# Query weight tiles loaded ahead of x turned in an eight-core transformer layer

## The diff under test

The four transfers of x turned are issued behind the first four query weight tiles and no longer ahead of them. The gate rows stand behind query unit 7 on TensorE, the squares of x turned behind the high parts of units 6 to 9 on ScalarE, and their sums behind the low parts of units 7, 8 and 9 on VectorE. What comes of them (`sum_x`, `x_mean`, the turned gate logits, the softplus, the decay) and the folding of the first query chunk stand one to seven units later. The masks keep their place, ahead of tile 4, and the number of bytes and of instructions is the same.

```diff
--- before.py
+++ after.py
@@ -67,6 +67,8 @@
 LAG = 6
 LAST = 4
 AHEAD = 3
+
+Q_FIRST = 4
 
 
 
@@ -250,10 +252,11 @@
         def _(sp):
             sp.dma_start(cols_sb[:], cols).then_inc(cols_in, 16)
             sp.dma_start(flat(res[:, :, :]), x_own).then_inc(own_in, 16)
-            for j in range(HELD):
-                sp.dma_start(raw[:, j, :], x_turned[j]).then_inc(xT_in[j], 16)
             for n in range(TILES):
-                if n == HELD:
+                if n == Q_FIRST:
+                    for j in range(HELD):
+                        sp.dma_start(raw[:, j, :], x_turned[j]).then_inc(xT_in[j], 16)
+                if n == Q_FIRST:
                     sp.dma_start(masks_sb[:], masks).then_inc(masks_in, 16)
                 if n == V0 // 2 + 2:
                     for q in range(HELD):
@@ -437,8 +440,6 @@
                 square(0, c)
             for c in range(CHUNKS):
                 take_h(0, c)
-            for j in range(HELD):
-                square_xT(j)
 
 
             def softplus():
@@ -452,16 +453,18 @@
 
             for i in range(ND):
                 hi(Q0 + i)
-                if i == 2:
+                if 6 <= i < 6 + HELD:
+                    square_xT(i - 6)
+                if i == 10:
                     act.wait_ge(gate_done, 1)
                     nc.scalar.activation(halves[0:H, :], ps[0:H, GATE, :], ACT.Copy).then_inc(gate_taken, 1)
-                if i == 10:
+                if i == 14:
                     softplus()
                 if i == 11:
                     take_q(0)
                 if i == 13:
                     take_qT(0)
-                if i == 14:
+                if i == 15:
                     act.wait_ge(gate_v, 5)
                     nc.scalar.activation(decay_hi.rearrange("p j m -> p (j m)"), squares, ACT.Copy).then_inc(decay_h, 1)
             for i in range(BUFS - 1):
@@ -661,7 +664,9 @@
 
 
             sums = [(0, t * PER_CHUNK, PER_CHUNK) for t in range(1, HELD)] + [(0, 2, 2), (0, 1, 1)]
-            for j, (to, at, n) in enumerate(sums):
+
+            def sum_squares_xT(j):
+                to, at, n = sums[j]
                 dve.wait_ge(xT_squared, min(j + 2, HELD))
                 if j:
                     dve.wait_ge(squares_added, j)
@@ -706,15 +711,20 @@
 
             for i in range(ND):
                 lo(Q0 + i)
-                if i == 4:
+                if 7 <= i < 9:
+                    sum_squares_xT(i - 7)
+                if i == 9:
+                    for j in range(2, HELD + 1):
+                        sum_squares_xT(j)
+                if i == 11:
                     dve.wait_ge(x_summed, 1)
                     nc.vector.tensor_scalar(x_mean[:], ps[:, X_SUM, 0:NS], 1.0 / D, RMS_EPS, ALU.mult,
                                             ALU.add).then_inc(x_mean_ready, 1)
                 if i == 8:
                     norm_mean(0, NORM)
-                if i == 9:
+                if i == 12:
                     gate_logits()
-                if i == 12:
+                if i == 14:
                     log_gates()
                 if i == 13:
                     take_qT(0)
@@ -876,13 +886,14 @@
 
             pe.wait_ge(const_set, 8)
             pe.wait_ge(gate_v, 1)
-            for t in range(HELD):
-                pe.wait_ge(xT_in[t], 16)
-                for k in range(t * PER_CHUNK, (t + 1) * PER_CHUNK):
-                    ins = nc.tensor.matmul(ps[0:H, GATE, :], gate_w[:, k, :], xT[:, k, :],
-                                           start=k == 0, stop=k == ND - 1)
-                if t == HELD - 1:
-                    ins.then_inc(gate_done, 1)
+            def gate_rows():
+                for t in range(HELD):
+                    pe.wait_ge(xT_in[t], 16)
+                    for k in range(t * PER_CHUNK, (t + 1) * PER_CHUNK):
+                        ins = nc.tensor.matmul(ps[0:H, GATE, :], gate_w[:, k, :], xT[:, k, :],
+                                               start=k == 0, stop=k == ND - 1)
+                    if t == HELD - 1:
+                        ins.then_inc(gate_done, 1)
 
             def sum_x():
 
@@ -915,11 +926,13 @@
 
             for i in range(ND):
                 query(i)
-                if i == 3:
+                if i == 7:
+                    gate_rows()
+                if i == 10:
                     sum_x()
                 if 4 <= i < 4 + CHUNKS:
                     sum_squares(0, NORM, i - 4)
-                if i == 8:
+                if i == 11:
                     pe.wait_ge(gate_taken, 1)
                     pe.wait_ge(x_mean_ready, 1)
                     for j in range(NS):
```

## What the kernel has to compute

```python
def _rmsnorm(x, g, eps=RMS_EPS):
    xf = x.astype(jnp.float32)
    y = xf * lax.rsqrt(jnp.mean(xf * xf, axis=-1, keepdims=True) + eps)
    return (y * g.astype(jnp.float32)).astype(x.dtype)

def _forgetting_attention(h, w_in, b_f, w_out):
    b, s, _ = h.shape
    A = ATTN_WIDTH
    proj = h @ w_in
    q = _heads(proj[..., :A]) * (HEAD_DIM ** -0.5)
    k = _heads(proj[..., A:2 * A])
    v = _heads(proj[..., 2 * A:3 * A])
    f_logit = proj[..., 3 * A:].astype(jnp.float32) + b_f.astype(jnp.float32)
    cum = jnp.cumsum(jax.nn.log_sigmoid(f_logit), axis=1).transpose(0, 2, 1)
    outs = []
    for t0 in range(0, s, Q_BLOCK):
        L = t0 + Q_BLOCK
        t, kpos = _positions(t0, L)
        logits = (jnp.einsum('bhqd,bhkd->bhqk', q[:, :, t0:L], k[:, :, :L]).astype(jnp.float32)
                  + cum[:, :, t0:L, None] - cum[:, :, None, :L])
        mask = kpos[None, :] <= t[:, None]
        p = jax.nn.softmax(jnp.where(mask, logits, -jnp.inf), axis=-1)
        outs.append(jnp.einsum('bhqk,bhkd->bhqd', p.astype(v.dtype), v[:, :, :L]))
    return _merge_heads(jnp.concatenate(outs, axis=2)) @ w_out

def _swiglu(h, w_gate_up, w_down):
    gu = h @ w_gate_up
    g, u = gu[..., :D_FF], gu[..., D_FF:]
    return (jax.nn.silu(g) * u) @ w_down

# DEPTH = 1, so the one layer is this; all float32
h = _rmsnorm(x, norm_mix[0]);  x = x + _forgetting_attention(h, ...)
h = _rmsnorm(x, norm_ffn[0]);  x = x + _swiglu(h, ...)
return _rmsnorm(x, final_norm)
```

## Baseline

| what | before |
|---|---|
| time, median of 3 (lowest to highest) | 580.5 us (579.71 to 582.08) |
| span of the profiled execution, slowest core (all cores) | 584.9 us (577.7 to 584.9) |
| busy: TensorE / VectorE / ScalarE / GpSimd | 85% / 78% / 72% / 11% |
| HBM read and rate over the span | 181.33 MB, 311 GB/s |
| gate rows on TensorE (32 matmuls) | 16.8 us busy, from 10.52 us on |
| landing of an x turned tile, median from its issue | 12.8 us |

### One profiled run, no edit

How to read it: one execution, slowest core, us unless ns; L and a number is a source line. 1 busy time by engine, 2 the same in 40 slices (tenths; PEclk the granted TensorE clock), 3 DMA queues, 4 the chain that set the end, 5 groups by cost and what they waited for, 6 DMA issues and landing times.

```text
span 584.9 us, 6133 instructions; the slowest of 8 cores (577.7 to 584.9 us)
## 1 busy us (share of the span) xinstructions
PE 495.9 (85%) x2146; PEld 358.4 (61%) x2146; DVE 453.8 (78%) x453; ACT 418.8 (72%) x501; POOL 64.9 (11%) x61
## 2 busy tenths in 40 slices
PE   2997699799989999999788878878888878887885
PEld 0285588599877767788566556547565444454543
DVE  1868999547677989999777777778777877777884
ACT  4659788568676999988776667677677676666672
POOL 3020254635102100000000000000000001010000
PEclk9998888889998988888878998897898999989998
DMA  8999999656899999999999999999999999999961
GB/s 229 336 327 341 337 333 314 216 158 218 266 335 337 338 341 332 338 343 335 340 341 328 339 344 338 342 336 336 341 340 338 336 336 340 332 334 336 338 237 40
DMA packets 25950, 182.25 MB, mean 312 GB/s; under 512 B 3008, under 2 KB 3520, under 8 KB 4032
## 3 DMA queue, kind: packets, MB, share of 16 engines
q1 hardware_dynamic: 25920, 181.87, 92.7%
HBM read 181.33 MB, written 0.52 MB: 311 GB/s over the span
## 4 chain that ended last, share of the span: by engine, by line
DMA 58%; PE 18%; DVE 12%; ACT 6%; issue 4%; SPq 1%; POOL 1%; POOLq 0%; DVEq 0%; ACTq 0%
DMA raw<-weights 58%; DVE w_lo L582 9%; PE ps L844 8%; PE ps L1029 4%; ACT w_hi L353 4%; PE ps L851 2%; PE ps L980 1%; PE ps L984 1%; PE ps L982 1%; POOL wide L319 1%; DVE rows L612 0%; ACT rows L537 0%; PE ps L953 0%; SPq L273 0%; SPq L254 0%
## 5 line engine op out<-in xcount | busy, mean ns | idle before, releaser
L582 DVE TENSOR_TENSOR w_lo<-raw,w_hi 128x1024 fp32r<-128x1024 f32 x328 | 392.2, 1233 | 92.9 <-ACT w_hi L353 91.8
L353 ACT ACTIVATE w_hi<-raw 128x1024 fp32r<-128x1024 f32 x328 | 331.4, 1051 | 108.1 <-DMA raw<-weights 92.4
L844 PE MATMUL ps<-w_lo,h_stat 128*128 128x512 f32 x384 | 135.6, 437 | 7.8 <-DVE w_lo L582 7.6
L844 PE MATMUL ps<-w_hi,h_stat 128*128 128x512 f32 x384 | 135.2, 436 | 2.1 <-ACT w_hi L353 2.1
L844 PEld LDWEIGHTS ps<-w_lo,h_stat 128*128 128x128 f32 x384 | 76.0, 210 | 40.6 <-DVE w_lo L582 27.2
L844 PEld LDWEIGHTS ps<-w_hi,h_stat 128*128 128x128 f32 x384 | 77.6, 212 | 21.0 <-ACT w_hi L353 3.5
L844 PE MATMUL ps<-w_lo,aT 128*128 128x512 f32 x176 | 64.0, 446 | 13.5 <-DVE w_lo L582 13.1
L844 PE MATMUL ps<-w_hi,aT 128*128 128x512 f32 x176 | 59.1, 418 | 3.0 <-ACT w_hi L353 2.5
L851 PE MATMUL ps<-fold,rows 128*128 128x64 f32 x240 | 36.0, 298 | 28.7 <-ACT rows L537 23.9
L319 POOL TENSOR_TENSOR wide<-res,cols_sb 128x256 f32<-128x256 f32 x12 | 13.1, 1099 | 414.6 <-DVE res L653 411.6
L851 PEld LDWEIGHTS ps<-fold,rows 128*128 128x128 f32 x240 | 32.1, 208 | 40.9 <-ACT rows L537 33.3
(11 more groups left out here) (117 smaller groups left out, 364.0 us busy)
## 6 DMA issues: line engine op xcount, KB each, us to landing
raw<-weights SPq DMA_DIRECT2D x163, 1024.0 KB, 32.8
raw<-x_turned SPq DMA_DIRECT2D x4, 1024.0 KB, 12.8
raw<-x_by_quarter SPq DMA_DIRECT2D x4, 1024.0 KB, 19.8
raw<-weights SPq DMA_DIRECT2D x2, 512.0 KB, 29.4
res<-x_own SPq DMA_DIRECT2D x1, 512.0 KB, 5.6
out<-wide SPq DMA_DIRECT2D x4, 128.0 KB, 1.9
masks_sb<-masks SPq DMA_DIRECT2D x1, 384.0 KB, 27.4
cols_sb<-cols SPq DMA_DIRECT2D x1, 58.0 KB, 2.1
```

The costliest lines, as they stand in the source:

```text
L353: nc.scalar.activation(w_hi[:, u % BUFS, :], raw[:, slot_of(n), u % 2 * UNIT:(u % 2 + 1) * UNIT], ACT.Copy).then_inc(hi_ready, 1)
L582: nc.vector.tensor_tensor(w_lo[:, u % BUFS, :], raw[:, slot_of(n), u % 2 * UNIT:(u % 2 + 1) * UNIT], f32(w_hi[:, u % BUFS, :]), ALU.subtra ...
L844: ins = nc.tensor.matmul(out(b), stat(b), w[:, u % BUFS, b * width:(b + 1) * width], start=start(b) and part == 0, stop=stop and part == 1 ...
```

## On the chip

Change in run time: +3.2%.

| kernel | time, median (lowest to highest) | ratio to the kernel before, 95% interval |
|---|---|---|
| before | 580.4 us (579.7 to 582.1) | 1 |
| changed | 599.5 us (597.2 to 600.6) | 1.0321 (1.0293 to 1.0349) |

The change costs 19 us. It was forecast slower by 10 us, at most 596 us.

What follows compares the result with a forecast made beforehand. Bound by DMA until tile 4 at 37.9 us, then by the ScalarE, VectorE and TensorE chain: +10 us at the query scaling, about +2 us softplus and decay, 2 us regained, so +10 us: 590.5 us, between 584 and 596 us.

Steps and rivals of the forecast that it cites:

- Tile 4 lands when it did, and earlier query units buy nothing.: Start: weight tile 4 should land at the same 37.9 us; units 0 to 7, done earlier, only run into a wait.
- Late squares and sums put x_mean near 52 us, and ScalarE stands at the query scaling until 55.5 us.: Behind tile 4: VectorE's sums and low parts last until about 51.3 us, then x_mean and two roots; query scaling +10 us.
- The gate rows end near 40 us and cost little.: TensorE, before the keys: the gate rows, 16.8 us of work, end near 40 us and cost little.
- TensorE's clock has no cost in the sum and stands only as a possible gain.: TensorE: no clock loss counted; a higher clock might regain the delay and up to 4 us, 577 us; faster 0.05.
- The full clock that was hoped for in the key stage: Strongest opposing case: TensorE, idle longer before the keys, gets full clock instead of about 0.8 from 80 to 120 us.
- 2 us of 12 are regained in the key stage.: Key stage, behind the decay: 2 us of the 12 us delay regained there or by a higher TensorE clock.
- What the attention loses is lost at the end.: Attention: DMA stands still for want of free slots, later runs at full rate, so the attention's loss stays, +10 us.
- 12 us for the decay: Up to the decay: +10 us at the query scaling, about 2 us more for softplus and decay no longer under query units.

## Afterwards

### Why the prediction was wrong in size and right in direction

The measured outcome is 599.5 us against 580.4 us. Its main cause is that the gate rows, the squares and the sums of x, which before were done while the queries' weights were still landing, now hold up the engines behind 37 us, when the weight tile of query units 8 and 9 (tile 4) is there and nothing else need be waited for. The last part of the decay starts at 68.4 us instead of 52.8 us, and the attention and with it the DMA come later by as much. With the same late landing of x turned, but all this work put ahead of query unit 8 and what follows from it (softplus, first fold, decay) at about its old units, the kernel took 587.6 us (ratio 1.010 instead of 1.032).

- *Tile 4 lands when it did, and earlier query units buy nothing.* Right. The unit starts on ScalarE at 37.0 us (37.9 us before), with 8.8 us of idle time ahead of it.
- *Late squares and sums put x_mean near 52 us, and ScalarE stands at the query scaling until 55.5 us.* Right in mechanism and 2 us short: x_mean came at 54.0 us by the median of the cores (55.4 us on the slowest) and the scaling started at 57.3 us on the slowest. Luck helped: x_mean was over 3 us late there, and GpSimd's two roots took 1.6 us where the sum had 1.9 + 1.5 us. With only squares and sums moved ahead of unit 8, x_mean came at 48.7 us and the kernel took 591.2 us, 8 us less. No other single move gave back as much; since the granted clock from 55 to 60 us rose with it from 0.50 to 1.00, a part of the gain is the clock's.
- *The gate rows end near 40 us and cost little.* Wrong, and the step that failed first. With 16.8 us of work this end means a start near 23 us, but in TensorE's order they stand behind unit 7: on the slowest core they started at 28.2 us and ended at 44.6 us. The own tokens' last sum stands behind them, and VectorE waited 3.6 us for it, until 45.8 us, ahead of low part 9 and the sums of x. With that one sum ahead of the gate rows, x_mean came 3.1 us and the decay 5.3 us earlier, and the ratio was 1.023 instead of 1.032 (intervals that just touch, and the two were not run side by side).
- *TensorE's clock has no cost in the sum and stands only as a possible gain.* Wrong in sign. On the slowest core TensorE waited 4.3 us for VectorE from 48 us on, and the granted clock was at its half level, 1.2 GHz, from about 50 to 64 us. The small matmuls that x_mean and the scaling wait for took 1.70 us instead of 0.95 us (the sum of x) there. With 24 matmuls more, whose result nobody reads, in such waits the clock was full from 50 to 60 us on every core, the gate rows took 13.9 instead of 15.4 us (medians), the decay started 4.7 us earlier and the ratio was 1.021 (not run side by side either). This and the last point overlap: moving the own sum also kept the clock full from 50 to 60 us, so their gains must not be added. The full clock that was hoped for in the key stage did come in part (0.83 from 80 to 100 us and 1.00 from 100 to 120 us, against 0.81 and 0.79 before, on the slowest cores), and no gain is to be seen.
- *2 us of 12 are regained in the key stage.* Wrong. From the decay to the probabilities the changed kernel took 63.9 us against 60.7 us, 3.2 us more. All five kernels with the first fold, the softplus and the decay at their new, later units took 62.8 to 63.9 us there; the three with them at or near their old units took 59.5 to 60.7 us. So it goes with these later places. The time is in waits of VectorE: between the decay and the probabilities it sat idle for 9.2 us against 5.8 us before (medians of the cores). On core 0 it waited for the second fold of the queries and for key rows that TensorE turned behind six score matmuls, where the kernel before had at most 0.3 us at either place:

```profile
74.48 0.43 DVE L620 TENSOR_TENSOR e_stat<-ps,e_stat 128x256 fp32r<-128x256 f32 x1 [1.23 <-ACT e_stat L396]
...
94.56 0.69 DVE L632 TENSOR_TENSOR wide<-ps,cols_sb 128x512 f32<-128x512 f32 x1 [1.29 <-PE ps L966]
```

TensorE's granted clock was 0.66 there both from 68.6 to 78.6 us and from 88.6 to 98.6 us, against 0.93 and 0.96 as long behind the decay before. The score matmuls ahead of the second wait started 0.43 us apart and not 0.23 us; by an estimate from these two numbers, six of them at the half clock cost 1.2 us, about this wait. No run took the waits or the clock of this stage away by itself, so its cause is argued and stays open.

- *What the attention loses is lost at the end.* Right. The probabilities came 18.8 us later and the time grew by 19.2 us. By 180 us the DMA had moved 6.7 MB less, which is 20 us at its full rate. The four kernels compared in this way stretched from 5.7 to 26.8 us of delay and from 6.6 to 24.9 us of time.

So the forecast of 10 us was 12 us for the decay less 2 us regained; measured were 15.6 us and 3.2 us more. Of the 9 us that it fell short, 3.6 us are the decay's, where the wait behind the gate rows and the half clock were put at nothing, and 5.2 us the key stage's. The two halves of the change were also run apart: the new order of transfers alone took 594.1 us and the new placement alone 605.9 us. Neither half is harmless, and the placement is less bad with the new order, since the gate rows, behind unit 7, then start at 28 us instead of 38 us.

The Trainium skill, "TensorE: Matmul & The Clock Gate", Part 1, gives TensorE two clock states, 1.2 and 2.4 GHz, and start-to-start times of 426.7 and 215.7 ns for a matmul of 512 columns. The chain of waits of the changed kernel agrees closely on the first: its score matmuls (128x512) stand 0.43 us apart at 94 us, and 0.23 us at 99 us (start us, us, what).

```profile
94.28 0.43 PE ps L995
...
98.87 0.23 PE ps L995
```

### What to carry to other kernels

Work that fills a wait for DMA must stay ahead of the instruction that waits, on every engine: with its data brought later but the work kept ahead of the wait, this kernel lost 1.0%, and with the work behind the wait 3.2%, as free work had become work on the critical path. Before moving a long group of matmuls, look at what small result stands behind it in TensorE's order and who waits for that; here 1.3 us of matmuls behind 16.4 us held VectorE. Where slots and not bytes limit the DMA later on, a delay of the compute stage can come out at the end in full: here it did, though DMA had 58% of the chain of the kernel before.

### What the runs showed of the hardware

With twenty-four matmuls more, whose result nobody read, the kernel came out 1.1% faster (ratio 1.021 instead of 1.032, each against its own run of the kernel before): the granted clock from 50 to 60 us was 1.00 where it had been 0.50 to 0.75, and the small matmuls that VectorE waited for there ran faster. The plain float32 gate rows, 16 matmuls of 512 columns with two records each, showed the clock too: they took 16.4 us on the slowest core, with the clock at half for about the first 5 us, and 13.9 us with the full clock, which is 0.87 us for each matmul.
